# Eight of fifteen scan steps on GpSimd, and lag kernels stored as shifted copies for a Toeplitz matrix read in two DMAs

**Trace summary.** How to read it: one execution, slowest core, us unless ns; L and a number is a source line. 1 busy time by engine, 2 the same in 40 slices (tenths; PEclk the granted TensorE clock), 3 DMA queues, 4 the chain that set the end, 5 groups by cost and what they waited for, 6 DMA issues and landing times.

```text
span 398.6 us, 8825 instructions; the slowest of 8 cores (392.3 to 398.6 us)
## 1 busy us (share of the span) xinstructions
PE 349.6 (88%) x3332; PEld 271.7 (68%) x3332; DVE 220.8 (55%) x475; ACT 119.0 (30%) x285; POOL 61.4 (15%) x98
## 2 busy tenths in 40 slices
PE   0384899999997999999976777999999999999994
PEld 0220798865555444465434667899999999999993
DVE  2889999999979898995788641324000000000015
ACT  3330735565723344552050323222000000000024
POOL 2200058342010022031800200630000000000000
PEclk9995799999999999999998898999999999999999
DMA  7999997348827645746999992866778676774001
GB/s 181 320 333 319 342 321 245 89 103 214 246 80 221 205 141 178 265 113 204 111 112 261 283 336 86 288 247 248 275 255 292 247 289 247 298 243 180 2 0 59
DMA packets 17080, 84.47 MB, mean 212 GB/s; under 512 B 3216, under 2 KB 5520, under 8 KB 8336
## 3 DMA queue, kind: packets, MB, share of 16 engines
q1 hardware_dynamic: 14608, 80.28, 61.5%
q0 software_dynamic: 1280, 2.62, 5.7%
q10 hardware_dynamic: 1152, 1.02, 0.8%
HBM read 82.28 MB, written 1.64 MB: 211 GB/s over the span
## 4 chain that ended last, share of the span: by engine, by line
PE 74%; DVE 10%; DMA 7%; issue 4%; ACT 3%; POOL 1%; DVEq 1%; SPq 0%; ACTq 0%; POOLq 0%
PE banks L947 18%; PE banks L958 10%; PE banks L628 9%; DMA ring<-in_weights 4%; PE banks L932 4%; PE banks L586 4%; PE banks L864 4%; PE banks L598 4%; PE banks L511 3%; PE banks L649 3%; DMA xW<-in_x 3%; PE banks L530 2%; PE banks L563 1%; PE banks L887 1%; PE banks L744 1%
## 5 line engine op out<-in xcount | busy, mean ns | idle before, releaser
L947 PE MATMUL banks<-h,ring 128*128 128x144 f32 x576 | 72.0, 286 | 0.0
L947 PEld LDWEIGHTS banks<-h,ring 128*128 128x128 f32 x576 | 71.2, 190 | 0.0
L1703 DVE TENSOR_TENSOR fT<-gs,banks 128x144 f32<-128x144 f32 x18 | 5.5, 304 | 99.2 <-ACT gs L1274 99.2
L628 PE MATMUL banks<-ring,xf 128*128 128x512 f32 x112 | 49.6, 596 | 0.0
L958 PE MATMUL banks<-fT,ring 128*128 128x144 f32 x320 | 40.8, 286 | 0.0
L958 PEld LDWEIGHTS banks<-fT,ring 128*128 128x128 f32 x320 | 39.9, 190 | 0.0
L628 PEld LDWEIGHTS banks<-ring,xf 128*128 128x128 f32 x112 | 20.7, 190 | 23.4 <-issue 23.4
L1274 ACT ACTIVATE gs<-banks 128x144 f32<-128x144 f32 x18 | 5.2, 291 | 99.7 <-PE banks L947 99.7
L511 PE MATMUL banks<-ring,condT 128*2 128x512 f32 x192 | 25.5, 630 | 8.0 <-DMA ring<-in_weights 7.9
L530 PE MATMUL banks<-sq,ones_d 128*128 128x336 f32 x16 | 7.8, 652 | 16.0 <-ACT sq L1130 16.0
L586 PE MATMUL banks<-xW,ring 128*128 128x208 f32 x96 | 19.0, 349 | 0.2 <-ACT xW L1138 0.2
(11 more groups left out here) (258 smaller groups left out, 562.2 us busy)
## 6 DMA issues: line engine op xcount, KB each, us to landing
ring<-in_weights SPq DMA_DIRECT2D x67, 1024.0 KB, 7.3
xf<-in_x SPq DMA_DIRECT2D x7, 512.0 KB, 4.2
toep<-kb_dram POOLq DMA_DIRECT2D x16, 128.0 KB, 9.6
brow<-in_rows SPq DMA_DIRECT2D x3, 512.0 KB, 22.3
xW<-in_x SPq DMA_DIRECT2D x1, 1344.0 KB, 10.2
out_tokens<-res SPq DMA_DIRECT2D x2, 288.0 KB, 2.2
braw<-in_bc SPq DMA_DIRECT2D x1, 512.0 KB, 17.3
cc<-in_bc SPq DMA_DIRECT2D x1, 512.0 KB, 23.9
```

The costliest lines, as they stand in the source:

```text
L628: last = mm(B[i % 2][:, :], xf[i % 2][:, k, :], w_rows(k), start=(k == 0), stop=(k == KT - 1))
L947: last = mm(B[f % 4][:, TOK * e:TOK * e + TOK], w_tile(i, KT * e + k), h2[:, k, :], start=(k == 0), stop=(k == KT - 1))
```

**Old kernel.**

| what | before |
|---|---|
| time, median of 3 runs | 400.08 us (399.77 to 400.62) |
| the profiled execution: its time, and the span of its slowest core | 400.12 us, 398.6 us |
| busy share of TensorE, VectorE, ScalarE, GpSimd | 88%, 55%, 30%, 15% |
| chain that ended last: TensorE, VectorE, DMA | 74%, 10%, 7% |
| `toep` reads on GpSimd: number, size, issue to landing | 16, 128 KB, 9.6 us |
| mean of a 128x128 TENSOR_TENSOR on GpSimd (hop chain) | 0.70 to 0.71 us |
| the two strided residual loads (`xres`): time of their issue on SyncE | 14.92 us |

**Task.**

```python
def _ssm_mixer(u, h0_f, h0_b, p, l):
    ...
    y = uf * p['ssm_d'][l].astype(F32)
    for di, (h0, rev) in enumerate(((h0_f, False), (h0_b, True))):
        ...
        lam_bar = jnp.exp(lam * dt)
        b_bar = ((lam_bar - 1.0) / lam)[..., None] * bmat
        bu = jnp.einsum('blgh,gph->blgp', ug, b_bar)
        h = _diag_scan(bu, lam_bar, h0, rev)       # h[t] = lam_bar * h[t-1] + bu[t]
        y = y + jnp.einsum('blgp,ghp->blgh', h, cmat).real.reshape(Bn, L, D_SSM)
        finals.append(h[:, 0] if rev else h[:, -1])
```

**Modification.** GpSimd does scan steps 1 to 8 between its hops, with its own scratch; VectorE waits for them once (`scan_passed`) and does steps 9 to 15. ScalarE no longer stores the lag kernels. GpSimd stores each part eight times instead, shifted by one chunk position each time, so that the array in memory has the layout of the matrix, and reads it with two DMAs of 128 partitions. The residual tokens stand a second time at the end of the input `x`, contiguous, and come with one DMA instead of two strided ones.

```diff
-    kb_dram = nc.dram_tensor("kb_dram", [NPAIR * 32, LAGS * HD], F32).ap()
+    kb_dram = nc.dram_tensor("kb_dram", [CH, HD, G * P], F32).ap()
...
-        for c0, n, o in ((C_OWN, OWN, 0), (C_OCTX, OCTX, OWN)):
-            sp.dma_start(view(xres, o, [[TOK, KT], [1, n]]), dview(A["x"], c0, [[KT * NTOK, P], [NEAR, KT], [1, n]])).then_inc(sem("xres_in"), 16)
+        sp.dma_start(view(xres, 0, [[1, KT * TOK]]), dview(A["x"], KT * NTOK, [[XROW, P], [1, KT * TOK]])).then_inc(sem("xres_in"), 16)
...
+        def lag_windows(n):
+
+            pool.wait_ge(sem("kb_evac"), n + 1)
+            for w in range(CH):
+                nc.gpsimd.dma_start(dview(kb_dram, (CH - 1 - w) * HD * G * P + 8 * n * P, [[P, 8], [G * P, HD], [1, P]]),
+                                    kbp[n][:, w * HD:w * HD + P]).then_inc(sem("kb_out"), 16)
+
+        def scan(lo, hi):
+
+            for j in range(lo, hi):
...
+                h3, t3 = (view(kc, K_INV + 4 * Q * e, [[2 * Q, 2], [Q, 2], [1, Q]]) for e in range(2))
+                TT(t3, li, cur(True), ALU.mult).then_inc(sem("pool_step"), 1)
+                n_pool[0] += 1
+                step(TT(h3, lr, cur(False), ALU.mult))
+                step(TT(t3, t3, nxt, ALU.add))
+                step(TT(nxt, h3, t3, ALU.add))
+
         pool.wait_ge(sem("chain_ready"), 1)
+        pool.wait_ge(sem("v_evac"), 8)
         for i in range(LINK):
+            if i == LINK - 1:
+                for n in range(4):
+                    lag_windows(n)
+            else:
+                scan(*((1, 4), (4, 7), (7, 9))[i])
+            if i == LINK - 2:
+                pool.sem_inc(sem("scan_passed"), 1)
...
-        pool.wait_ge(sem("kb_out"), 64)
+        pool.wait_ge(sem("kb_out"), 64 * CH)
         pool.wait_ge(sem("taps"), 2)
-        rk = LAGS * HD
-        for s in range(CH):
-            for par in range(2):
-                nc.gpsimd.dma_start(view(toep, par * P, [[2 * P, NPAIR], [1, P]], 16 * s, 16),
-                                    dview(kb_dram, par * 16 * rk + (CH - 1 - s) * HD, [[rk, 16], [32 * rk, NPAIR], [1, P]])).then_inc(sem("toep_in"), 16)
+        for h in range(2):
+            nc.gpsimd.dma_start(view(toep, h * G // 2 * P, [[1, G // 2 * P]]),
+                                dview(kb_dram, h * G // 2 * P, [[G * P, P], [1, G // 2 * P]])).then_inc(sem("toep_in"), 16)
-        pool.wait_ge(sem("xres_in"), 32)
+        pool.wait_ge(sem("xres_in"), 16)
...
-        pe.wait_ge(sem("toep_in"), 256)
+        pe.wait_ge(sem("toep_in"), 32)
...
         def lags_out(n):
             act.wait_ge(sem("kb_done"), n + 1)
             A_(kbp[n][:, :], B[4 + n % 2][:, 0:LAGS * HD], ACT.Copy).then_inc(sem("kb_evac"), 1)
-            act.wait_ge(sem("kb_evac"), n + 1)
-            nc.scalar.dma_start(dview(kb_dram, n * P * LAGS * HD, [[LAGS * HD, P], [1, LAGS * HD]]), kbp[n][:, :]).then_inc(sem("kb_out"), 16)
...
             else:
-                scan(*((1, 4), (9, 11))[i - 5])
+                if i == 5:
+                    dve.wait_ge(sem("scan_passed"), 1)
+                scan(*((9, 11), (12, 13))[i - 5])
...
             if i == 5:
-                scan(4, 9)
+                scan(11, 12)
             if i == 6:
                 far_step(i - 2)
-                scan(11, BL)
+                scan(13, BL)
```

More of the change, by code:

```diff
@@ L38 @@
 NTOK = NEAR + FAR * P
+XROW = KT * (NTOK + TOK)
 GROUP_OF = (0, 0, 0, 0, 1, 2, 2)
@@ L332, in far_in @@
             n = KT * P
-            sp.dma_start(view(xf[i % 2], 0, [[1, n]]), dview(A["x"], KT * NEAR + i * n, [[KT * NTOK, P], [1, n]])).then_inc(sem(f"xf{i % 2}_in"), 16)
+            sp.dma_start(view(xf[i % 2], 0, [[1, n]]), dview(A["x"], KT * NEAR + i * n, [[XROW, P], [1, n]])).then_inc(sem(f"xf{i % 2}_in"), 16)
         def rows_in(g):
@@ L346, in _ @@
         sp.dma_start(kc[:, 0:K_LATE], dview(A["consts"], 0, [[NK, P], [1, K_LATE]])).then_inc(sem("consts_in"), 16)
-        sp.dma_start(view(xW, 0, [[1, KT * NEAR]]), dview(A["x"], 0, [[KT * NTOK, P], [1, KT * NEAR]])).then_inc(sem("xW_in"), 16)
+        sp.dma_start(view(xW, 0, [[1, KT * NEAR]]), dview(A["x"], 0, [[XROW, P], [1, KT * NEAR]])).then_inc(sem("xW_in"), 16)
         chunks(*range(AT_WIN + 1))
@@ L450, in _ @@
                                     dview(z_dram, 16 * g0 * CH * CHW + s * CHW, [[CH * CHW, 16], [16 * CH * CHW, ng], [1, CHW]])).then_inc(sem(f"u8{half}_in"), 16)
+        def lag_windows(n):
[5 more added lines that the diff above has]
+            for j in range(lo, hi):
+                cur = lambda flip: view(st, (SR if flip else 0) + SPOS * j, [[-SR if flip else SR, 2], [SD + (BL - 2 * j) * SPOS, 2], [1, Q]])
+                nxt = view(st, SPOS * (j + 1), [[SR, 2], [SD + (BL - 2 * j - 2) * SPOS, 2], [1, Q]])
+                lr = view(lam8, 0, [[0, 2], [Q, 2], [1, Q]])
+                li = view(lam8, 2 * Q, [[2 * Q, 2], [Q, 2], [1, Q]])
+                h3, t3 = (view(kc, K_INV + 4 * Q * e, [[2 * Q, 2], [Q, 2], [1, Q]]) for e in range(2))
[4 more added lines that the diff above has]
+                step(TT(nxt, h3, t3, ALU.add))
         pool.wait_ge(sem("chain_ready"), 1)
+        pool.wait_ge(sem("v_evac"), 8)
         for i in range(LINK):
+            if i == LINK - 1:
[5 more added lines that the diff above has]
+                pool.sem_inc(sem("scan_passed"), 1)
             f = lambda flip: view(F, Q if flip else 0, [[2 * Q, 2], [-Q if flip else Q, 2], [1, Q]])
@@ L1818, in core_tokens @@
     sets = [near] + [latents[j * OWN:(j + 1) * OWN][::way] for j in slot_blocks(core)]
+    sets.append(np.concatenate([latents[core * OWN:(core + 1) * OWN], context[core * OCTX:(core + 1) * OCTX]]))
     return np.ascontiguousarray(np.concatenate([x.reshape(-1, KT, P).transpose(2, 1, 0).reshape(P, -1) for x in sets], axis=1))
@@ L1867, in build_program @@
     nc = bass.Bass("TRN2", target_bir_lowering=False)
-    shapes = {"x": [P, KT * NTOK], "weights": [NCHUNK, P, CHUNK], "params": [P, NV], "bc": [P, 4, Q, HD], "consts": [P, NK], "rows": [3, P, 8 * P]}
+    shapes = {"x": [P, XROW], "weights": [NCHUNK, P, CHUNK], "params": [P, NV], "bc": [P, 4, Q, HD], "consts": [P, NK], "rows": [3, P, 8 * P]}
     ins = {name: nc.dram_tensor(f"in_{name}", s, F32, kind="ExternalInput").ap() for name, s in shapes.items()}
```

**Estimate beforehand.** The prediction took VectorE's in-order scan and products, and TensorE's wait for the Toeplitz matrix, to bound the kernel before the outputs. Sum: 400.1 - 4.5 (earlier last gather) - 1 (wait, slow gather) + 2 (slower VectorE) = 396.6 us, range 394.0 to 399.8 us.

**After the run.** The edit saved 1.2% of the run time.

The changed kernel took 395.51 us (394.02 to 396.14, 4 runs) against 400.11 us: a ratio of 0.9876, 95% interval 0.9856 to 0.9895. The spans of its cores have a mean of 391.55 us; in the one profiled execution of the kernel before the mean was 394.4 us.

A forecast was written before the change was run, and what follows sets the result against it.

The forecast's parts named there:

- Eight scan steps leave VectorE, the last gather comes 4.5 us earlier: VectorE before the last gather: eight steps of 1.39 us, 11.1 us, leave it; gather at 213.0 us, 4.5 us earlier.
- VectorE is slower beside GpSimd, 2 us on the path through the lag kernels: VectorE while GpSimd scans: 25 us at an estimated 15% slowing cost 3.7 us, of which 2 us count on the path.
- GpSimd ends its steps near 163 us, nothing waits: GpSimd's eight scan steps, about 3.1 us each, end near 163 us, before VectorE takes the scan up near 184 us.
- The matrix lands near 210 us, just in time: Toeplitz matrix for TensorE: the two long reads, without the strided residual load beside them, land near 210 us, in time.
- The gather ran slowly after the wait, about 1 us more: TensorE at the last gather: its wait before goes, and the slow eight matmuls after it (1.34 us); about 1 us gained.

**Why the prediction was right in its time and wrong in its main term.**

**The main cause.** The gain is that of the transfers. With the shifted copies, the two wide reads and the contiguous residual load alone, and all scan steps on VectorE, the kernel took 393.93 us against 398.57 us (ratio 0.9886, interval 0.9859 to 0.9913); the whole change gave 0.9876 on its own chip. With the scan on GpSimd alone it was 2.4 us slower than before (mean span 397.1 us against 394.7 us, over the cores with a granted clock of 0.95 or more, as all spans in this part). With the new transfers the DMA queues run dry sooner (on core 5 near 228 us instead of 240 us), and TensorE then hardly stops any more in the middle of its matmuls to wait for its next block of instructions: 0.2 us of such stops per core instead of 3.0 us, and the end of the output projection comes 2.8 us earlier.

**The time.** Forecast were 396.6 us, in 394.0 to 399.8 us; measured 395.51 us. That it held is luck: one term was far too large and another was missing.

**"Eight scan steps leave VectorE, the last gather comes 4.5 us earlier": the term that failed.** With the 2 us that the sum took off for VectorE's slowing, a last gather 2.5 us earlier was forecast; in the changed kernel it came 1.7 us earlier (51.7 to 49.9 us after the third gather). The larger error is that the sum carried this lead to the end of the kernel: on top of the new transfers the scan is worth 0.6 us of span (391.29 to 390.65 us). Two things ate it. First, VectorE is slower beside GpSimd: with the eight steps left out on both engines the span was 2.5 us shorter (388.12 us), and the last gather came 4.4 us earlier than before (47.3 us). Second, the lead is lost behind the last gather: the scan brought that gather 3.1 us forward (53.1 to 49.9 us), the end of the output projection only 0.7 us (88.3 to 87.6 us); of the difference the stops make 0.9 us, which grew again from 0.2 to 1.1 us per core, as the queues ran dry at 232 instead of 228 us. The rest is not traced to its cause.

**"VectorE is slower beside GpSimd, 2 us on the path through the lag kernels": right.** The fourth gather came about 2 us later (18.2 to 20.4 us) and as early as before with the steps left out. VectorE hands its vector to ScalarE late (ScalarE waits 3.36 us for it), ScalarE then copies the first lag kernel late, and TensorE waits 1.44 us for that copy. Both sides lengthen: VectorE's operation from 0.75 to 0.96 us, GpSimd's from 0.46 to 0.79 us. "SBUF — State Buffer" of the Trainium skill, in its section "SBUF: two separate sides", calls the port pair that GpSimd shares with a VectorE operation of two SBUF inputs "an exclusive lock, not a bandwidth split"; the traces agree: with the new transfers alone two VectorE operations of 0.29 us took 1.18 and 1.38 us, each ending 0.16 us after a GpSimd operation that had begun just before it.

**"GpSimd ends its steps near 163 us, nothing waits": right.** The last step ended at 163.0 us (162.23 + 0.79), some 24 us before VectorE took the scan up at 187.6 us.

**"The matrix lands near 210 us, just in time": right, and undervalued.** The two reads were issued from 196.83 us and had landed by about 208 us; TensorE came to the matrix at 214.33 us and did not wait, where it had stood 2.71 us before. But the sum gave the transfers nothing besides that wait, and they carried the gain. The narrow reads held all DMA engines at 102 to 108 GB/s; the wide ones ran at 287 to 367 GB/s beside the same weights. With the queues dry earlier, TensorE's stops in the state matmuls and the gate projection fell from 3.0 to 0.2 us per core when the scan stayed on VectorE. The contiguous residual load alone halved them (3.0 to 1.6 us) and gave a ratio of 0.9955 without moving the last gather: SyncE issued it in 0.48 us instead of 14.92 us, and the six weight transfers behind it were issued 9 us earlier, counted from the third gather. On one chip the mean span was 394.2 us before, 392.4 us with this load alone and 391.5 us with the copies and wide reads as well, so of the transfers' gain the load alone gives about two thirds; yet put back to its strided form in the changed kernel it cost nothing that shows (391.3 us). "DMA: Bandwidth & Descriptors" of the Trainium skill, in "Rules for kernel authors", asks for "128 partitions, ≥1 MiB per DMA"; the trace agrees, with 313 GB/s against 107 GB/s in the window from 198 to 202 us.

**"The gather ran slowly after the wait, about 1 us more": came, and was largely given back.** From the start of the last gather to the output projection's first matmul the changed kernel took 2.5 us (mean of eight cores) against 3.6 us before. But TensorE then idled about 3.5 us until the states were ready, as it had before, and the stretch at the lower clock only moved: on core 5 the window from 218 to 222 us had a granted clock of 0.50 before, the level of 1.2 GHz, and in the changed kernel the window from 224 to 228 us has it, in which TensorE is busy throughout.

**What a stop waits for.** "Runtime: NRT & Kernel Launch" of the Trainium skill says under "Instruction fetch mechanics" that the sequencer fetches its next instructions through a DMA queue of its own. The traces agree: all 39 stops of five kernels between 222 and 246 us lie at three places of TensorE's program, 256 instructions apart, and each ends 0.8 to 1.6 us after a 16 KB packet of the queue of kind instruction has landed. That full queues make the block late rests on a comparison of kernels: at the most frequent place it landed 5.1 to 5.4 us (means of eight cores) after TensorE had begun the 256 instructions ahead of it in four kernels whose queues were full, 2.7 us with the new transfers alone, whose queues were running dry by then.

**What stays open.** The shifted copies and wide reads were not run without the contiguous load, so their shares in the gain are known in one order only. And the whole change did not gain on every chip: on the one where it stood beside the transfers alone it took 413.89 us against 398.57 us before, with a granted clock near 0.90 on 26 of 48 cores, while the transfers alone took 393.93 us; on its own chip all 32 cores had 0.965 or more. Why is not known.

**What to carry to other kernels.**

Read the DMA share beside the rate: fully busy engines at 105 GB/s are a cost to everything queued behind them, long after the transfer that caused it, even if nobody waits for that transfer itself; here TensorE's own instructions were among it. Look at the issuing engine as well: two strided loads that kept SyncE for 14.92 us held up six weight transfers. Work taken off an engine on the path is worth only what the next limit leaves (here the matrix, then VectorE's own slowing, then the stops), so run each part of a change alone. Before work is moved to GpSimd, count what its company costs VectorE in that stretch: here 2.5 us of span for eight steps that took VectorE 11.1 us (1.39 us each). And measure the whole on more than one chip.

**What the runs showed of the hardware.**

TensorE stops for 0.2 to 3.5 us in the middle of a row of matmuls without a wait on a semaphore, at places 256 of its instructions apart, until 0.8 to 1.6 us after a 16 KB instruction packet has landed (39 stops in five kernels); this came to 3.0 us per core in the kernel before, whose queues ran dry near 240 us, and to 0.2 us with the new transfers alone, where they ran dry near 228 us. Sixteen reads of 128 KB, each into 16 partitions with rows of 512 bytes, kept all DMA engines busy at 102 to 108 GB/s, before and while the strided residual load ran, and at 100 to 108 GB/s without it; taking that load out did not bring the last gather forward (51.7 and 51.9 us). A VectorE operation of two inputs that takes 0.29 us alone took 1.18 and 1.38 us when a GpSimd operation of 1.04 and 1.33 us had begun just before it.
